# No barrier between the stages of a layer, and token parts taken straight from the banks

### Which function is being tuned?

```python
for l in range(DEPTH):
    mod = jax.nn.silu(c) @ w_ada[l] + b_ada[l]
    sh1, sc1, g1, sh2, sc2, g2 = jnp.split(mod[:, None, :], 6, axis=-1)
    h = x * (1.0 + sc1) + sh1
    y, yc = mixer_sublayer(h, hc, need_ctx, w_in[l], ...)
    x = layer_norm(ALPHA * x + g1 * y, ln1_g[l], ln1_b[l])
    h = x * (1.0 + sc2) + sh2
    x = layer_norm(ALPHA * x + g2 * peer(h, peer_w_q[l], ...), ln2_g[l], ln2_b[l])

def peer(h, w_q, sub_keys, u_tab, v_tab):
    q = (hf @ w_q).reshape(n, PEER_HEADS, 2, PEER_DKEY // 2)
    s = jnp.einsum('nhpd,pkd->nhpk', q, sub_keys)
    s_top, i_top = lax.top_k(s, K)
    cand = s_top[:, :, 0, :, None] + s_top[:, :, 1, None, :]
    best, pos = lax.top_k(cand.reshape(n, PEER_HEADS, K * K), K)
    g = softmax_f32(best)
    a = gelu(einsum(h, u_tab[idx])); out = einsum(a * g, v_tab[idx])
```

### What does the change do?

The three stages of a layer share one set of semaphores, and the barrier stands only between the layers. Each hand-over has semaphores of its own: the mixer's first products wait for the token and weight parts one by one, and the first job takes the weights' low part before the tokens' low part. The mixer's first transfers wait for the first low weights; `peer`'s first weight transfer waits for the last output product, and each of its transposes for its own tile of `h2`. `peer` no longer copies turned tokens to on-chip memory: all eight half tiles have a bank of their own, ScalarE makes the high part and VectorE every low part from the bank. The second modulation vectors are loaded after the whole merge and the last weight blocks, at other addresses.

```diff
@@ -148,19 +148,19 @@
         for l in range(DEPTH):
-            for stage in (modulation, mixer, peer):
-
-                own, sems = ExitStack(), []
-
-                def stage_sem(name):
-                    sems.append(nc.alloc_semaphore(name=name))
-                    return sems[-1]
-
-                with own:
-                    stage(l, {**S, "sem": stage_sem, "own": own})
-                if (l, stage) != (DEPTH - 1, peer):
-                    nc.clear_and_free_semaphores(sems)
-                    nc.all_engine_barrier()
+            own, sems = ExitStack(), []
+
+            def stage_sem(name):
+                sems.append(nc.alloc_semaphore(name=name))
+                return sems[-1]
+
+            with own:
+                shared = {**S, "sem": stage_sem, "own": own}
+                for stage in (modulation, mixer, peer):
+                    stage(l, shared)
+            if l != DEPTH - 1:
+                nc.clear_and_free_semaphores(sems)
+                nc.all_engine_barrier()
 
@@ -197,10 +197,10 @@
     ada_w = [at(kib, ADA_COLS, BC) for kib in (108, 116, 124, 132, 140, 148, 176, 184)]
-    brow = at(172, BC)
-    modc = at(174, 2, 2, KT)
-    cin = at(174.5, 2, KT)
-    csig = at(174.75, 2, KT)
+    brow = at(196, BC)
+    modc = at(198, 2, 2, KT)
+    cin = at(198.5, 2, KT)
+    csig = at(198.75, 2, KT)
     zT, w1, w2, vecs, w3 = filter_inputs(at)
@@ -216,6 +216,9 @@
     ada_ready, ada_added = sem("ada_ready"), sem("ada_added")
+
+    S.update(first_high=high_ready, first_low=low_ready, h_high=h_high, h_low=h_low, filter_in=filter_in)
+    S.update(small_in=small_in, N_SMALL=N_SMALL, N_FILTER=N_FILTER)
 
@@ -313,7 +316,6 @@
                 ins.then_inc(h_raw, 1)
-            dve.wait_ge(low_ready, 2)
 
@@ -419,7 +421,7 @@
     resid = at(112, 2, D)
-    mod2 = at(132, 2, 2, D)
+    mod2 = [at(164, 2, D), at(124, 2, D)]
     h2 = at(48, NT, D)
@@ -513,6 +515,9 @@
 
+    h2_ready = sem("h2_ready")
+    S.update(h2_ready=h2_ready, out_ps=out_ps)
+
     T_LAG, E_LAG, O_LAG = 2, 2, 3
@@ -564,6 +569,7 @@
 
+            sp.wait_ge(S["first_low"], 2)
             load(AHEAD)
@@ -610,12 +616,12 @@
 
-            sp.wait_ge(merged, 2 * KT)
-            for s in range(NS):
-                sp.dma_start(mod2[:, 0, s, :], mod[s, 4 * D:5 * D].partition_broadcast(P)).then_inc(mod2_in, 16)
-                sp.dma_start(mod2[:, 1, s, :], mod[s, 3 * D:4 * D].partition_broadcast(P)).then_inc(mod2_in, 16)
             for i in range(N_MAIN + 2, N_BLOCKS):
                 load(i)
+            sp.wait_ge(merged, 3 * KT)
+            for s in range(NS):
+                sp.dma_start(mod2[0][:, s, :], mod[s, 4 * D:5 * D].partition_broadcast(P)).then_inc(mod2_in, 16)
+                sp.dma_start(mod2[1][:, s, :], mod[s, 3 * D:4 * D].partition_broadcast(P)).then_inc(mod2_in, 16)
 
@@ -970,8 +976,9 @@
                 dve.wait_ge(mod2_in, 32 * NS)
-                step(dve.tensor_tensor(h2[:, t, :], x[:, t, :], mod2[:, 0, t // 2, :], ALU.mult))
-                step(dve.tensor_tensor(h2[:, t, :], h2[:, t, :], mod2[:, 1, t // 2, :], ALU.add))
+                step(dve.tensor_tensor(h2[:, t, :], x[:, t, :], mod2[0][:, t // 2, :], ALU.mult))
+                dve.tensor_tensor(h2[:, t, :], h2[:, t, :], mod2[1][:, t // 2, :], ALU.add).then_inc(h2_ready, 1)
+                dve.wait_ge(h2_ready, t + 1)
             dve.wait_ge(norm_done, NQT)
@@ -981,6 +988,14 @@
                         pe.wait_ge(low_ready if n else high_ready, i + 1 - AHEAD)
+                    if i < AHEAD:
+                        if n == 0:
+                            pe.wait_ge(S["first_high"], i + 1)
+                            pe.wait_ge(S["h_high"], KT)
+                        elif n == 1:
+                            pe.wait_ge(S["first_low"], i + 1)
+                        else:
+                            pe.wait_ge(S["h_low"], KT)
                 return before
@@ -1007,7 +1022,8 @@
                     last = split_product(pe, ps[:, j % 2, 0:n], lambda p, k: block_part(b, p, k, col, P),
-                                         lambda p, k: h_parts[p][:, k, 0:n], KT, before=arrives(b) if first else None)
+                                         lambda p, k: h_parts[p][:, k, 0:n], KT, last_low="left" if j else "right",
+                                         before=arrives(b) if first else None)
                 if j == len(jobs) - 1 or jobs[j + 1][2] != b:
@@ -1015,6 +1031,7 @@
                 if j == 0:
+                    pe.wait_ge(S["filter_in"], 16 * S["N_FILTER"])
                     pe.matmul(ps[0:HID, HIDDEN_BANK, 0:TX], w1[0:EMB, :], zT[0:EMB, :], start=True, stop=True
@@ -1223,7 +1240,6 @@
     h_parts = [placed("h_high", 16, KT, NT * P), placed("h_low", 32, KT, NT * P)]
-    hT = placed("h", 32, KT, NT * P, dt=f32)
     h2 = at(48, NT, D)
@@ -1233,8 +1249,8 @@
     chosen = at(117, 2, SLOTS)
-    skn = at(118, 2, P)
-    skT = at(119, 2, NKEYS)
+    skn = at(188, 2, P)
+    skT = at(151, 2, NKEYS)
     gate = at(120, 2, PEER_H, TOPK)
     tif = at(122, HP, TOPK)
...
@@ -1276,9 +1292,9 @@
     high_ready, low_ready = sem("wq_high_ready"), sem("wq_low_ready")
-    h_high, h_low, h_low_dve = sem("h_high"), sem("h_low"), sem("h_low_by_vector")
+    h_high, h_low = sem("h_high"), sem("h_low")
     vec_in = sem("vec_in")
-    ht_ps, ht_ready = sem("ht_ps"), sem("ht_ready")
+    ht_ps = sem("ht_ps")
     key_in, key_ps, key_ready = sem("key_in"), sem("key_ps"), sem("key_ready")
@@ -1305,6 +1321,13 @@
 
+    def h_turned(n):
+        return ps[:, n, :].rearrange("p (a b) -> p a b", b=P)
+
+    def h_part(part, n):
+        k0, t = 4 * (n % 2), n // 2
+        return h_parts[part][:, k0:k0 + 4, t * P:(t + 1) * P]
+
     def scores_at(h):
@@ -1319,6 +1342,7 @@
 
+            sp.wait_ge(S["out_ps"], NQT)
             load(0)
@@ -1349,13 +1373,8 @@
 
-            for n in range(2 * NQT):
-                part = (slice(None), slice(4 * (n % 2), 4 * (n % 2) + 4), slice(n // 2 * P, (n // 2 + 1) * P))
-                if n % 2 == 0:
-                    pool.wait_ge(h_high, n + 1)
-                    low(h_parts[1][part], hT[part], h_parts[0][part], h_low)
-                if n in (1, 3):
-                    block_low(n // 2)
+            for c in range(2):
+                block_low(c)
             for c in range(2, C0):
@@ -1403,10 +1422,8 @@
             for n in range(2 * NQT):
-                t, k0 = n // 2, 4 * (n % 2)
-                part = (slice(None), slice(k0, k0 + 4), slice(t * P, (t + 1) * P))
-                act.wait_ge(ht_ready, n + 1)
-                act.activation(h_parts[0][part], hT[part], ACT.Copy).then_inc(h_high, 1)
+                act.wait_ge(ht_ps, n + 1)
+                act.activation(h_part(0, n), h_turned(n), ACT.Copy).then_inc(h_high, 1)
                 if n in (1, 3):
@@ -1476,16 +1493,8 @@
             for n in range(2 * NQT):
-                t, k0 = n // 2, 4 * (n % 2)
-                dve.wait_ge(ht_ps, n + 1)
-                dve.tensor_copy(hT[:, k0:k0 + 4, t * P:(t + 1) * P], ps[:, 4 + n % 4, :].rearrange("p (a b) -> p a b", b=P)
-                                ).then_inc(ht_ready, 1)
-
-            for n in range(1, 2 * NQT, 2):
-                part = (slice(None), slice(4, 8), slice(n // 2 * P, (n // 2 + 1) * P))
                 dve.wait_ge(h_high, n + 1)
-                dve.tensor_tensor(h_parts[1][part], hT[part], h_parts[0][part].bitcast(f32), ALU.subtract
-                                  ).then_inc(h_low_dve, 1)
+                dve.tensor_tensor(h_part(1, n), h_turned(n), h_part(0, n).bitcast(f32), ALU.subtract).then_inc(h_low, 1)
 
@@ -1617,12 +1626,12 @@
                 t, k0 = n // 2, 4 * (n % 2)
-                if n >= 4:
-                    pe.wait_ge(ht_ready, n - 3)
+                pe.wait_ge(S["h2_ready"], t + 1)
                 for k in range(4):
-                    last = pe.transpose(ps[:, 4 + n % 4, k * P:(k + 1) * P], h2[:, t, (k0 + k) * P:(k0 + k + 1) * P], ident[:])
+                    last = pe.transpose(ps[:, n, k * P:(k + 1) * P], h2[:, t, (k0 + k) * P:(k0 + k + 1) * P], ident[:])
                 last.then_inc(ht_ps, 1)
             pe.wait_ge(key_in, 16)
+            pe.wait_ge(h_low, min(4, 2 * NQT))
             for q in range(2):
@@ -1650,8 +1659,7 @@
                     elif c == 0:
-                        pe.wait_ge(h_low, NQT)
-                        pe.wait_ge(h_low_dve, NQT)
+                        pe.wait_ge(h_low, 2 * NQT)
                     for k in range(KT):
```

More of the change, by code:

```diff
@@ L1268, in peer @@
     sbn = lambda n, shape, dt=f32: S["own"].enter_context(nc.sbuf_tensor(f"{n}_p{l}", shape, dt))
-    tv = sbn("tv", [P, HP, TOPK])
-    ti = sbn("ti", [P, HP, TOPK], u32)
+    tv = at(118, HP, TOPK)
+    ti = at(119, HP, TOPK, dt=u32)
     bv = sbn("bv", [P, PEER_H, TOPK])
```

### What did one profiled run look like?

The page is one execution under the profiler, slowest core; times in us unless marked ns, Lnnn a source line. Parts: engine busy times, 40 slices in busy tenths (PEclk is TensorE's granted clock), DMA queues, the critical chain, the costliest instruction groups (busy, mean ns, idle before and its releaser), DMA issues. The chain is left out here.

```text
span 3332.3 us, 36525 instructions
## 1 busy us (share of the span) xinstructions
PE 2269.1 (68%) x13236; PEld 1188.6 (36%) x13236; DVE 2008.4 (60%) x4963; ACT 891.0 (27%) x2054; POOL 1359.9 (41%) x911
## 2 busy tenths in 40 slices
PE   5999899877755555555555555489887575555555
PEld 2568577675411111111111111258687441111111
DVE  2334811366577787778777776434524667778775
ACT  1212732213222222222222221222632232222221
POOL 1213043424544444444444444134164454444441
PEclk7999999988977677778777777699998787777777
DMA  6812012316899999999999999472133599999996
GB/s 263 316 48 101 14 64 89 127 53 246 328 421 421 421 421 421 421 421 421 421 421 416 421 421 418 156 287 102 38 134 125 203 344 421 421 421 421 421 421 288
DMA packets 140360, 978.02 MB, mean 293 GB/s; under 512 B 18064, under 2 KB 19122, under 8 KB 23700
## 3 DMA queue, kind: packets, MB, share of 16 engines
q0 software_dynamic: 110592, 805.36, 58.7%
q1 hardware_dynamic: 26576, 169.29, 13.6%
q10 hardware_dynamic: 3012, 1.04, 0.1%
HBM read 974.48 MB, written 1.15 MB: 293 GB/s over the span
## 5 line engine op out<-in xcount | busy, mean ns | idle before, releaser
L1697 PE MATMUL ps<-arena 64*64 64x512 f32 x6144 | 1080.8, 836 | 834.2 <-ACT arena L1440 832.9
L1376 POOL DMA_INDIRECT arena<-in_peer_rows,arena x768 | 903.0, 1176 | 1035.7 <-PE ps L1697 933.6
L1584 DVE SCALAR_TENSOR_TENSOR arena<-arena 128x1024 f32<-128x1024 f32 x768 | 942.0, 1235 | 387.7 <-DMA arena<-in_peer_rows,arena 386.5
L1697 PEld LDWEIGHTS ps<-arena 64*64 64x64 f32 x6144 | 251.7, 172 | 1634.9 <-ACT arena L1440 1338.4
L631 POOL TENSOR_TENSOR mixer_w_low<-arena,mixer_w_high 128x2048 fp32r<-128x2048 f32 x66 | 308.7, 4678 | 509.8 <-ACT mixer_w_high L652 509.7
L1440 ACT ACTIVATE arena<-ident,arena 128x64 f32<-128x64 f32 x768 | 225.4, 340 | 417.8 <-DVE arena L1609 416.6
L1469 ACT ACTIVATE arena<-arena 128x2 f32<-128x2 f32 x384 | 78.0, 203 | 943.7 <-DVE arena L1584 943.2
L356 PE MATMUL ps<-mixer_h_high,mixer_w_high 128*128 128x512 f32 (+1 forms) x704 | 151.6, 359 | 30.7 <-PEq L163 20.7
L1609 DVE TENSOR_TENSOR arena<-arena 128x2 f32<-128x2 f32 x384 | 82.1, 214 | 141.5 <-ACT arena L1469 133.7
L652 ACT ACTIVATE mixer_w_high<-arena 128x2048 fp32r<-128x2048 f32 x66 | 125.8, 1907 | 90.9 <-PEq L990 90.9
L356 PE MATMUL ps<-mixer_h_low,mixer_w_high 128*128 128x512 f32 (+1 forms) x704 | 141.6, 344 | 0.0
(11 more groups left out here) (226 smaller groups left out, 3059.5 us busy)
## 6 DMA issues: line engine op xcount, KB each, us to landing
arena<-in_w_in SPq DMA_DIRECT2D x54, 1024.0 KB, 4.9
arena<-in_w_ada SPq DMA_DIRECT2D x48, 1024.0 KB, 8.6
arena<-in_peer_w_q SPq DMA_DIRECT2D x16, 1024.0 KB, 5.1
arena<-in_peer_rows,arena POOLq DMA_INDIRECT x768, 22.5
arena<-in_w_out SPq DMA_DIRECT2D x8, 1024.0 KB, 4.8
arena<-mod SPq DMA_DIRECT2D x12, 512.0 KB, 7.3
arena<-in_na_bias SPq DMA_DIRECT2D x2, 2048.0 KB
arena<-in_w_br_a SPq DMA_DIRECT2D x4, 1024.0 KB, 4.8
```

The source lines that it names most:

```text
L1376: pool.indirect_dma_start(out=rows[buf_of(n)], out_offset=None, in_=table, in_offset=bass.IndirectOffsetOnAxis(ap=idx[:, t % 2, s:s + 1], ...
L1584: dve.scalar_tensor_tensor(out=rows[b][:, 0:D], in0=rows[b][:, 0:D], scalar=1.0, in1=h2[:, t, :], op0=ALU.mult, op1=ALU.mult, accum_out=ac ...
L1697: ins = pe.matmul(acc(t)[side, bank, :], diag[own, n % ND, :], rows[b][own, D + half * 512:D + (half + 1) * 512], start=n % SLOTS == 0, st ...
```

### How long did it take before?

| what | value |
|---|---|
| time, median of 3 runs | 3332.07 us (3331.12 to 3340.6) |
| profiled execution: its time, its span | 3334.13 us, 3332.3 us |
| busy: TensorE, VectorE, GpSimd, ScalarE | 68%, 60%, 41%, 27% |
| mean granted TensorE clock | 0.829 |
| DMA over the span | 293 GB/s; 421 GB/s in nearly every slice of the gather stages |
| row gathers, 768 of them | median 22.5 us from issue to landing |
| query weights, 1 MB a transfer | 5.1 us from issue to landing |
| modulation vectors, 512 KB a transfer | 7.3 us from issue to landing |
| TensorE idle before the mixer's first product | 10.34 us in each layer, one wait each (products start at 57.79 and 2153.78 us) |
| TensorE idle for the ada weight chunks between 57 and 200 us | 3.6 us; between 2153 and 2180 us 2.6 us |

### Did it help?

Run time stayed within half a per cent, down by 0.15%.

The changed kernel takes 3330.53 us against 3336.18 us, medians of 20 runs each; the ratio is 0.9985, 95% interval 0.9978 to 0.9992. By the ratio that is 5.0 us less, 2.7 to 7.3 us by the interval (the medians lie 5.65 us apart), where 27 us were forecast. The profiled execution after spans 3321.2 us, 11.1 us less than the one before. It is the fastest of the 20, so its span is not the measured gain; a table further down separates the two.

A forecast was written before the change was run, and what follows sets the result against it. Row gathers, at 421 GB/s, were taken to set the pace behind mixer to peer, waiting for the first expert indices. Savings of 9 + 3 + 10 + 5 = 27 us gave 3305 us, with 3296 to 3316 us at 8 in 10.

The forecast's parts named there:

- TensorE starts the mixer at 53.3 us, 4.5 us saved in each layer: Modulation to mixer: the high product starts at about 53.3 us, not 57.8; 4.5 us less, the same in the second layer.
- Weight chunks come earlier, 3 us: Beside the mixer: weight chunks requested some 12 us earlier cut TensorE's short waits, 3 us in both layers together.
- Mixer to peer, first layer, 10 us: First layer's join to peer: weights and three turned tiles ready ahead, low product at about 719 to 720 us; 10 us.
- Mixer to peer, second layer, 5 us: Second layer's join to peer: two tiles turned ahead, queries at about 2598.6 us, not 2603.9; 5 us.
- The gather stages pass on what the joins give: Behind mixer to peer: what a join gives back moves the whole gather stage forward; no separate size.
- The rival, late modulation vectors that hold VectorE: Second modulation vectors delay VectorE's first modulated tile; with early weight transfers, about 3345 us; slower by over 0.3%: 0.02.
- early weight transfers in the way of short ones: Early weight transfers run into short ones on the path; with late vectors, about 3345 us; slower by over 0.3%: 0.02.

### Why was the prediction wrong?

The forecast was 3305 us, 27 us less than before. Measured were 5.0 us less (ratio 0.9985, 0.9978 to 0.9992), since the joins between the stages did not open: nothing of a stage started before the stage ahead of it had ended.

**The main cause.** The forecast took the explicit barrier for the only thing that holds the engines together between two stages. Each stage still stands in a block of engine programs of its own, and the end of a block is a meeting of all engines too. In the profile after, TensorE's first mixer product starts at 57.24 us (57.79 before) and not at 53.3, when the last high part of the tokens was done, with its idle time ended by its sequencer at the line that opens the block. With the same kernel, but the three stages of a layer in one block, it started at 53.39 us and the kernel took 3314.46 us, 19.3 us less than before (ratio 0.9942, 0.9925 to 0.9959), some 14 us more than the change saved. With only modulation and mixer in one block and peer apart, the first join opened, the second stayed at 11.0 us from the last modulated tile to the first query product, and the kernel took 15.3 us less than before.

**"TensorE starts the mixer at 53.3 us, 4.5 us saved in each layer": this step failed.** 0.55 us came in the first layer and 0.3 us in the second (from its first transpose to its first mixer product 26.1 us, 26.5 before). The path from the first product to the filter's product in the first layer looks 1.1 us shorter as well, 7.3 us (57.24 to 64.50) after 8.4 us (57.79 to 66.16), but that is not a gain of the new order (weights' low part ahead of the tokens' low part). With the old kernel in its old order, and only the token parts of peer changed, it took 7.1 us (58.98 to 66.10), and in the second layer it is 5.4 us before and after. What differs is the granted clock of TensorE, 0.61 in the second product before (61.5 to 64.2 us) and 1.00 in the second product of the other two.

**"Weight chunks come earlier, 3 us": wrong on its own.** These are the transfers of modulation weights that run beside the mixer. Their requests moved by 0.7 us (58.61 to 57.91), for the same cause. But with one block a layer the first of them go out at 46.10 us, 12.5 us earlier than before, and TensorE's idle time for them between 57 and 200 us was still 3.8 us (3.6 before). It is one wait, and it ends at 164.74 us (169.68 before). The chunk that ends it is requested at 159.32 us (164.46 before): the chunks have three buffers, and the program has a request wait until the chunk three places before it has been used. So early requests for the first chunks could not shorten this wait. In the second layer the waits were 2.7 us with one block (2.6 before).

**"Mixer to peer, first layer, 10 us": half of it.** From the last modulated tile to the first row gather it took 52.7 us after 57.6 us, 4.9 us less. To the product with the tokens' low part, which the forecast named, it took 14.4 us (17.8 before), and the forecast had some 8. 2.9 us of that is the part that needs no open join: tokens taken straight from the banks, measured alone in the old kernel. 0.8 us is the shorter meeting (the tile ends at 708.89 and TensorE starts at 709.44; before 711.76 and 713.13). The remaining 1.2 us were not traced. The weight block was not there ahead of time and no tile was turned ahead of time. With one block a layer this join took 46.6 us, 11.0 less than before, and 7.6 us to the low product, so the size was right for a join that is open.

**"Mixer to peer, second layer, 5 us": nothing.** From the last modulated tile to the first row gather it took 38.3 us after 38.0 us. The first query weights, requested at 2588.70 us and in use from 2594.51 us, held ScalarE between the second and the third half tile; the key transposes wait for the fourth low part, and so started at 2597.52 us. With one block it took 32.8 us, 5.2 less than before.

**The gather stages pass on what the joins give: right.** These stages run from a layer's first row gather to the second layer's first instruction on TensorE, or to the end. Over the old kernel, the changed one and three variants they took 2054.7 to 2058.8 us in all. With one block a layer the time outside them fell by 19.4 us, and the measured time by 19.3.

**The rival, late modulation vectors that hold VectorE: did not happen.** They are requested from 647.27 us in the first layer, and VectorE's first use of them, at 671.85 us, follows the operation ahead of it (670.59 us, 1.22 long) without a stop. In the second layer they are requested from 2551.57 us, and the first use at 2574.20 us follows without a stop too. The other half of this rival, early weight transfers in the way of short ones, had no chance in the changed kernel, where nothing went out early; with one block a layer they did go out early, and the kernel was 19.3 us faster all the same.

**What the forecast would have missed even with open joins.** With one block, the four joins give 4.4 + 4.4 + 11.0 + 5.2 = 25 us (the second 4.4 from the second layer's first transpose to its first mixer product: 2118.17 to 2140.22 us, where it was 2127.32 to 2153.78); the forecast had 24 for them and 3 for the weight chunks. Some 6 us were lost again: GpSimd may then make the low parts of the first query weights while VectorE is still normalising the last tile. The timeline of that kernel, first layer:

```profile
701.45 1.23 DVE L371 TENSOR_TENSOR arena<-arena 128x1024 f32<-128x1024 f32 x1
702.71 3.25 DVE L372 TENSOR_TENSOR arena<-arena 128x1024 f32<-128x1024 f32 x1
705.99 3.25 DVE L982 TENSOR_TENSOR arena<-arena 128x1024 f32<-128x1024 f32 x1
709.27 1.22 DVE L983 TENSOR_TENSOR arena<-arena 128x1024 f32<-128x1024 f32 x1
```

```profile
702.36 5.79 POOL L1372 TENSOR_TENSOR w_low_p<-arena,w_high_p 128x1024 fp32r<-128x1024 f32 x2 [49.77 <-ACT w_high_p L1417]
```

The two VectorE operations that overlap GpSimd's two take 3.25 us in place of 1.23, 4.0 us together; in the second layer one does, 2.0 us more:

```profile
2577.21 2.51 POOL L1372 TENSOR_TENSOR w_low_p<-arena,w_high_p 128x1024 fp32r<-128x1024 f32 x1 [25.82 <-ACT w_high_p L1417]
...
2577.56 3.25 DVE L372 TENSOR_TENSOR arena<-arena 128x1024 f32<-128x1024 f32 x1
```

25 less 6 is 19 us, as measured. From the first mixer product to the last modulated tile this trace takes 3.1 and 2.5 us more than before, 5.6 us in the two layers. That GpSimd is what slows them is read from the overlap and was not tried by moving its work away. The same two operations took 1.22 us each with peer in a block of its own, where GpSimd makes these parts later. The old kernel's mixer shows the like, with a product of two on-chip inputs that takes 0.43 us alone and 4.59 us beside GpSimd's 4.54:

```profile
2526.16 0.43 DVE L948 TENSOR_TENSOR merged_m<-merged_m,arena 128x256 f32<-128x256 f32 x1
...
2540.47 4.54 POOL L631 TENSOR_TENSOR mixer_w_low<-arena,mixer_w_high 128x2048 fp32r<-128x2048 f32 x1 [1.68 <-ACT mixer_w_high L652]
2540.69 4.59 DVE L948 TENSOR_TENSOR merged_m<-merged_m,arena 128x256 f32<-128x256 f32 x1
```

The Trainium skill, page "SBUF — State Buffer", section "SBUF: two separate sides", states that VectorE operations with two on-chip inputs and GpSimd operations that read on-chip memory share a port pair as "an exclusive lock, not a bandwidth split". These traces agree: VectorE's operation that starts 0.35 us after GpSimd's of 2.51 us ends 1.09 us behind it (2580.81 and 2579.72 us), where it takes 1.23 us alone, and the one that starts 0.22 us after GpSimd's of 4.54 us ends 0.27 us behind it, where it takes 0.43 us alone.

### What carries over to other kernels?

Before counting on a removed barrier, look for every other point at which the engines meet; here the end of a block of engine programs is one, and stages must share a block for a hand-over by semaphore to work across them. In this trace such a meeting shows as several engines and a DMA queue starting within 0.2 us of each other, right after the slowest, with the idle time ended by a sequencer. The meeting itself is cheap, 0.5 us here; what costs is that nothing of the next stage, above all no weight transfer and no work on tiles that are long ready, can go ahead of it.

### What did the runs show of the hardware?

- The end of a block costs little of itself: 0.55 us from VectorE's last instruction to TensorE's first (708.89 to 709.44 us), and 1.37 us with the clearing of semaphores and the explicit barrier behind it (711.76 to 713.13 us). At the join from modulation to mixer it is 0.49 us (56.75 to 57.24) and 0.94 us (56.85 to 57.79), from GpSimd's last instruction.
- A VectorE addition or product of 128x1024 float32 with two on-chip inputs took 1.23 us alone and 3.25 us beside GpSimd's subtractions of the same size, and one of 128x256 took 0.43 us alone and 4.59 us beside GpSimd's subtraction of 128x2048. How long it is held goes by the length of GpSimd's instruction, not by its own.
- In the mixer's first products in the first layer TensorE's granted clock was 0.50 to 0.54, the lower of its two levels (1.2 GHz), in the first product of eight matmuls. In the next it was 1.00 in the changed kernel and 0.61 in the kernel before, which cost 1.1 us. The old kernel with only its token parts changed, whose program up to there is the old one, had 1.00 too, so this is no effect of the change.
- Timed runs of one and the same kernel differ by up to 12 us (3323.0 to 3335.42 us over 20), more than twice the gain that was to be measured; and the two gather stages, whose program is the same in every kernel, differ by 4 us between single executions.
